# Second differential attention: two score maps computed together, bias as two fp32r parts

### What does this kernel compute?

```python
def diff_attention(q, k, v, positions, rel_bias, lam):
    ...
        rel = positions[:, None, :] - pblk[:, :, None]
        bias = rel_bias[t5_bidirectional_bucket(rel)]
        bias = jnp.transpose(bias, (0, 3, 1, 2)).astype(jnp.float32)
        s1 = jnp.einsum('bhqd,bhkd->bhqk', qblk[0], k[0]).astype(jnp.float32) * scale + bias
        s2 = jnp.einsum('bhqd,bhkd->bhqk', qblk[1], k[1]).astype(jnp.float32) * scale + bias
        attn = jax.nn.softmax(s1, axis=-1) - lam * jax.nn.softmax(s2, axis=-1)
        return jnp.einsum('bhqk,bhkv->bhqv', attn.astype(vh.dtype), vh)
```

### Which lines change?

The two maps of a step go to two banks of their own, (0, 1) for even and (2, 3) for odd steps, in place of the halves of one of three banks. Both products over channels are issued one behind the other, on rows 0 to 63 and 64 to 127 of the array, with no wait between. The bias is added by fp32r matmuls of its high and its low part with an fp32r identity. VectorE makes these parts during the first feed-forward part (8 operations of 128x512 and a copy of the identity). Scores of step t now wait for the exponentials of step t - 2; before, of step t - 3.

```diff
--- before.py
+++ after.py
@@ -220,6 +220,10 @@
         FNR = area(0, D)
 
         SGB = area(4096, KT, 2, T)
+        DIFF_BANKS = ((0, 1), (2, 3))
+        ID_R2 = part("ident_r2", arena_at, 14336, P)[:, :]
+        BIAS_PARTS = [part(f"bias_{n}", arena_at, o, 4 * TT * T)[:, :].rearrange("p (h t k) -> p h t k", h=4, t=TT)
+                      for n, o in (("high", 14464), ("low", 0))]
         QT2, KT2, V2 = area(8192, 4, T), area(9216, 4, T), area(10240, TT, HALF)
         CS = area(11264, TT, 2 * T)
         CC = area(12288, 2, P)
@@ -880,7 +884,7 @@
                         act.wait_ge(sem("four_sb"), 4)
                         act.wait_ge(sem("four_mm"), 4)
                     for c in range(2):
-                        ins = f(PD[b][:, c, :], PS[:, b, c * T:(c + 1) * T], ACT.Exp,
+                        ins = f(PD[b][:, c, :], PS[:, DIFF_BANKS[t % 2][c], 0:T], ACT.Exp,
                                 bias=ST[:, 16 + 2 * b + c:17 + 2 * b + c],
                                 accum_out=ST[:, 22 + 2 * b + c:23 + 2 * b + c])
                     ins.then_inc(sem("diff_exp"), 1)
@@ -1335,17 +1339,23 @@
             pe.wait_ge(sem("four_sb"), 4)
             mm(PS[:, 7, 0:1], ones[0:1, :], ST[0:1, 79:80], start=True, stop=True).then_inc(sem("lam_mm"), 1)
 
-            def scores(t, c):
-                h, qt, bank = t // 2, t % 2, PS[:, t % 3, c * T:(c + 1) * T]
-                mm(bank, QT2[DH * c:DH * c + DH, h, qt * P:(qt + 1) * P], KT2[DH * c:DH * c + DH, h, :],
-                   start=True, stop=False)
-                return mm(bank, ident, BIAS2[:, h, qt, :], start=False, stop=True)
-
+            def two_scores(t):
+
+                h, qt, into = t // 2, t % 2, [PS[:, b, 0:T] for b in DIFF_BANKS[t % 2]]
+                if t >= 2:
+                    pe.wait_ge(sem("diff_exp"), t - 1)
+                for c in range(2):
+                    o = slice(DH * c, DH * (c + 1))
+                    mm(into[c], QT2[o, h, qt * P:(qt + 1) * P], KT2[o, h, :], start=True, stop=False)
+                for c in range(2):
+                    for n, bias in enumerate(BIAS_PARTS):
+                        ins = mm(into[c], ID_R2, bias[:, h, qt, :], start=False, stop=n == 1)
+                ins.then_inc(sem("diff_mm"), 1)
+
+            pe.wait_ge(sem("bias_parts"), 1)
             for t in range(8 + 3):
                 if t < 8:
-                    if t >= 3:
-                        pe.wait_ge(sem("diff_exp"), t - 2)
-                    scores(t, 0).then_inc(sem("diff_first_mm"), 1)
+                    two_scores(t)
                 if t >= 3:
                     s = t - 3
                     pe.wait_ge(sem("diff_turned_sb"), s + 1)
@@ -1353,9 +1363,6 @@
                         ins = mm(PS[:, 4 + s % 2, (s // 2) * P:(s // 2 + 1) * P], PT2[:, s % 2, kt * P:(kt + 1) * P],
                                  V2[:, kt, (s // 2) * P:(s // 2 + 1) * P], start=kt == 0, stop=kt == 1)
                     ins.then_inc(sem("diff_mixed"), 1)
-                if t < 8:
-                    pe.wait_ge(sem("diff_first_mm"), t + 1)
-                    scores(t, 1).then_inc(sem("diff_mm"), 1)
                 if 2 <= t < 10:
                     s = t - 2
                     pe.wait_ge(sem("diff_norm"), s + 1)
@@ -1798,7 +1805,14 @@
                 post_norm_rows(1, GGF, tt)
                 norm_rows(2, tt)
             norm_columns(2, VC[:, R_F1:R_F1 + 8], None)
-            copy_units(m1[0], m2[0])
+            for h in range(4):
+                copy_units(m1[0] + 10 + h if h else m1[0], m1[0] + 11 + h)
+                high, low = BIAS_PARTS
+                link(v.tensor_copy(high[:, h], BIAS2[:, h]))
+                ins = v.tensor_tensor(low[:, h], BIAS2[:, h], high[:, h], ALU.subtract)
+            link(ins)
+            v.tensor_copy(ID_R2, ident).then_inc(sem("bias_parts"), 1)
+            copy_units(m1[0] + 14, m2[0])
             split_until(down_done[0] - 1)
             norm(3, VC[:, R_MN:R_MN + 8], None, add_result(0.5, 2, "piece_mm", down_done[0]))
             copy_units(m2[0], mv[0])
@@ -1825,7 +1839,8 @@
                     b = t % 3
                     m = ST[:, 16 + 2 * b:18 + 2 * b]
                     dve.wait_ge(sem("diff_mm"), t + 1)
-                    link(v.tensor_reduce(m, PS[:, b, :].rearrange("p (c k) -> p c k", c=2), AX, ALU.max))
+                    b0 = DIFF_BANKS[t % 2][0]
+                    link(v.tensor_reduce(m, PS[:, b0:b0 + 2, 0:T], AX, ALU.max))
                     v.tensor_scalar(m, m, -1.0, None, ALU.mult).then_inc(sem("diff_max"), 1)
                 if t >= 1:
                     s = t - 1
```

### Where does the old version spend its time?

One profiled execution on the slowest core, in us unless ns is written; L12 is line 12 of the kernel. 1 busy time (PEld: TensorE's weight loads), 2 busy tenths in 40 slices (PEclk: granted clock), 3 DMA queues, 4 the chain that ended last, 5 costly groups with the idle time before them and its releaser, 6 DMA issues. The chain is left out here.

```text
span 1792.3 us, 27779 instructions
## 1 busy us (share of the span) xinstructions
PE 1497.0 (84%) x10967; PEld 903.3 (50%) x10968; DVE 697.8 (39%) x1305; ACT 420.5 (23%) x754; POOL 24.4 (1%) x48
## 2 busy tenths in 40 slices
PE   3997888878698898679977656659999899999998
PEld 1984622222232233123322111139998769889996
DVE  3634433232324223222422222155554544445554
ACT  2534400000000000000100000034443435244443
POOL 2000100000000000000000000000000000000000
PEclk9998889999899999889998888879999899999999
DMA  9757559999999989999999999964445621244460
GB/s 357 299 212 269 251 235 407 428 429 431 428 423 428 430 349 401 419 428 429 393 429 429 430 426 430 431 261 181 149 188 211 250 94 48 74 173 189 162 236 26
DMA packets 53873, 549.51 MB, mean 307 GB/s; under 512 B 4417, under 2 KB 5194, under 8 KB 41386
## 3 DMA queue, kind: packets, MB, share of 16 engines
q1 hardware_dynamic: 51240, 542.66, 73.0%
q0 software_dynamic: 1744, 3.53, 0.6%
q10 hardware_dynamic: 690, 0.48, 0.1%
HBM read 545.59 MB, written 1.07 MB: 305 GB/s over the span
## 5 line engine op out<-in xcount | busy, mean ns | idle before, releaser
L1187 PE MATMUL PS<-ring,HT 128*32 128x512 f32 x3008 | 373.3, 644 | 37.0 <-DMA ring<-in_w_gate_up 30.0
L1423 DVE TENSOR_TENSOR weights_low<-ring,weights_high 128x1024 fp32r<-128x1024 f32 x204 | 248.3, 1223 | 202.3 <-ACT weights_high L650 202.2
L916 PE MATMUL PS<-ht_high,weights_high 128*128 128x256 f32 x1024 | 293.8, 287 | 7.7 <-DVE weights_low L1423 5.2
L917 PE MATMUL PS<-ht_low,weights_high 128*128 128x256 f32 x1024 | 292.9, 286 | 0.0
L918 PE MATMUL PS<-ht_high,weights_low 128*128 128x256 f32 x1024 | 292.7, 286 | 0.0
L1187 PEld LDWEIGHTS PS<-ring,HT 128*32 128x32 f32 x3008 | 97.4, 117 | 290.6 <-issue 249.5
L650 ACT ACTIVATE weights_high<-ring 128x1024 fp32r<-128x1024 f32 x204 | 213.8, 1055 | 103.5 <-PE PS L918 98.8
L1745 DVE TENSOR_SCALAR arena<-PS 128x256 f32<-128x256 f32 x47 | 19.9, 424 | 555.0 <-PE PS L1187 555.0
L916 PEld LDWEIGHTS PS<-ht_high,weights_high 128*128 128x128 f32 x1024 | 200.0, 195 | 9.8 <-issue 9.7
L917 PEld LDWEIGHTS PS<-ht_low,weights_high 128*128 128x128 f32 x1024 | 200.0, 195 | 0.1
L918 PEld LDWEIGHTS PS<-ht_high,weights_low 128*128 128x128 f32 x1024 | 199.8, 195 | 0.0
(11 more groups left out here) (247 smaller groups left out, 1348.2 us busy)
## 6 DMA issues: line engine op xcount, KB each, us to landing
ring<-in_w_gate_up SPq DMA_DIRECT2D x64, 4096.0 KB, 26.5
ring<-in_w_down SPq DMA_DIRECT2D x32, 4096.0 KB, 29.9
ring<-in_w_in SPq DMA_DIRECT2D x7, 4096.0 KB, 13.6
ring<-in_w_ada SPq DMA_DIRECT2D x6, 4096.0 KB, 14.9
ring<-in_ffn_wg SPq DMA_DIRECT2D x4, 4096.0 KB, 14.1
ring<-in_ffn_wu SPq DMA_DIRECT2D x4, 4096.0 KB, 18.7
ring<-in_ffn_wd SPq DMA_DIRECT2D x4, 4096.0 KB, 14.0
ring<-in_w_out SPq DMA_DIRECT2D x2, 4096.0 KB, 13.7
```

The source lines that it names most:

```text
L916: mm(out_, lhs[0], rhs[0], start=first, stop=False, **kw)
L917: mm(out_, lhs[0], rhs[1], start=False, stop=False, **kw)
L1187: ins = mm(PS[CH * t:CH * (t + 1), c % INL, :].rearrange("p (u n) -> p u n", u=2), XTE[b][c % INL][:, KT // 2 * half + k, :], w[:, k, :, q ...
L1423: v.tensor_tensor(low, w, high, ALU.subtract).then_inc(sem("split_low"), 1)
```

### What were the times without the change?

| what | before |
|---|---|
| median of 3 runs | 1793.24 us (1792.71 to 1795.72) |
| the profiled execution | 1794.43 us, span 1792.3 us |
| TensorE busy (PE) | 1497.0 us (84%) |
| VectorE busy (DVE) | 697.8 us (39%) |
| ScalarE busy (ACT) | 420.5 us (23%) |
| the attention, 1458.5 to 1487.5 us | PE busy 26.79 us of 29.00, DVE 18.26, ACT 14.53 |
| 1210 to 1260 us, products of the first feed-forward part | PE busy 50.00 us of 50.00, DVE 26.11 |

### What did the forecast say?

TensorE was taken to bound the second block's attention. 1793.24 us less 6.3 for shorter steps, plus 0.6 for the clock, with 0 for VectorE's extra work, gave 1787.5 us, range 1785.0 to 1791.0.

### Did it help?

Change in run time: -0.35%.

| what | before | after |
|---|---|---|
| median of 7 runs each | 1793.24 us (1790.46 to 1796.34) | 1786.97 us (1784.75 to 1789.85) |
| ratio, with 95% interval | | 0.9965 (0.9952 to 0.9978) |
| the profiled execution | 1794.43 us, span 1792.3 us | 1789.85 us, span 1787.7 us |
| attention, first score to the first weight product behind it | 28.65 us (1458.48 to 1487.13) | 24.11 us (1461.17 to 1485.28) |

What follows compares the result with a forecast made beforehand.

Steps and rivals of the forecast that it cites:

- The step: Second block's attention: TensorE's step shrinks from 3.18 to 1.93 us, equal to VectorE's, so 2.1 us a step was taken.
- The start: Attention's start gains little: first maximum waits for VectorE's weight splits until 1462.51, step 2's scores for exponentials until about 1464.4.
- The price of the clock: TensorE idles about 3 us before step 2; a clock dip in the attention costs 1 to 3 us, 0.6 on average.
- Step 7's reduction: Last steps of the attention: this reduction starts at about 1476 instead of 1482.37, 6.3 us earlier.
- The part behind the attention: The tail of 5.1 us stays; behind it TensorE runs without gaps, so the gain reaches the end.
- The extra work on VectorE: Feed-forward part: about 5 us more work fits where VectorE is busy 26 us of 50; cost taken as 0.
- The way to end slower: Idle before step 2 halves the attention's clock, steps exceed 3 us, a weight split is delayed: 1798 us; slower 0.03.

### Why was the prediction right?

The forecast was 1787.5 us (1785.0 to 1791.0), faster with a chance of 0.78; measured were 1786.97 us against 1793.24, ratio 0.9965 (0.9952 to 0.9978).

**The main cause.** TensorE's work set the step of the attention, and the change cut it from 3.18 to 1.96 us in the steady steps. In the profiled executions the attention shrank from 28.65 to 24.11 us. The larger share comes from the two products over 64 channels, which are neighbours now and sit on different rows of the array: the pair takes the 0.63 us that each took alone. With this layout alone and the bias still in fp32, the step was 2.35 us (0.83 of the 1.22 us that a step gained), the attention 25.51 us and the time 1788.21 us, ratio 0.9968 (0.9949 to 0.9987). The bias in fp32r brings the other 0.39 us of a step (0.67 us for four matmuls instead of 1.06 for two). With all matmuls, banks and waits of the change, but the bias matmuls of the first map issued between the two products, the time was 1805.97 us, slower than before. Of the 19 us between that kernel and the change the order itself has the smaller part: with one more fp32 matmul of 128x256 in each step the clock stayed at 1.00, and less that matmul a step with the products apart comes to 2.78 us, 0.8 more than side by side, which is some 6.5 us in eight steps (estimates from that trace). The rest went with a granted clock of 0.50 from the third step to the end of the attention. The Trainium skill, in "TensorE: Matmul & The Clock Gate", Part 3, says that matmuls on different row groups of the array run concurrently and span about the time of one; the 0.63 us for both agree.

**The step, forecast at 2.1 us.** It is 1.96 us in the steady steps. TensorE was put at 1.93 us and has 1.97 (0.63 + 0.67 + 0.45 + 0.22); VectorE was put at 1.93 us and is busy for 1.93 (1478.55 to 1480.48). I had added a margin for handing over between the two engines, and the waits overlapped so well that none was needed. The first block's attention, with the same pair of products and the same kind of fp32r matmuls, was the right row to take the price from: 1.25 us forecast for the scores, 1.30 measured.

**The start, said to gain little.** The forecast had the first maximum wait for VectorE's weight splits as before, and the scores of step 2 for the first exponentials. Both came so: the scores of step 2 were forecast 5.9 us behind the first score and came after 6.0, and the first maximum came 4.0 us behind it, as before.

**The price of the clock, forecast at 0.6 us on average.** This term was mis-sized, though its mechanism was named. TensorE waited 3.34 us ahead of step 2, and the clock stood at 0.50 to 0.56 in the next 6 us. With that wait filled by seven matmuls of no use the clock stayed at 1.00 and the attention took 21.85 instead of 24.11 us: the fall cost 2.3 us. Step 7's reduction came 4.6 us earlier, counted from the first score (19.34 us behind it, 23.89 before), where the sum had 6.3 less 0.6 = 5.7: 1.7 us too little for the clock, and 0.6 us won back by steps shorter than forecast.

**The part behind the attention, forecast as unchanged.** It gained. Before, the clock stood at 0.66 in the 4.5 us from 1487.5 us on, behind the idle tail of the attention; after, it stood at 1.00 there, and the products up to the branch matmuls took 47.0 instead of 48.5 us. So the two errors, 1.7 us too little for the clock in the attention and 1.5 us of gain left out behind it, nearly cancel: the mechanism of the gain was right, but that the total came within 1 us of the forecast is in part luck. Why the clock survives the tail now is open. TensorE is busy 3.06 of 5.1 us in the tail before and 3.40 of 5.0 after, and no run changed the tail alone. The clock stood at 1.00 behind the tail also in the traces with the layout alone, with the filled wait, and with the products apart and one more matmul a step.

**The extra work on VectorE, forecast at 0.** Right: the stretch from the transposes ahead of the first feed-forward part to the first score is 259.67 us before and 259.70 after, for 4.7 us of work that VectorE did in time it had idled.

**The way to end slower.** I had given a clock at half for the whole attention as the strongest rival, with 1798 us, and slower a chance of 0.03. The change escaped it in all seven executions (none above 1789.85 us), but two relatives did not. The kernel before with nothing but its bias added by the fp32r parts took 1801.69 us, and its trace kept 0.50 from about 8 us into the attention on; two of its eight executions took only 1790.48 and 1792.00 us, so the same kernel does not end the same way each time. The change with the bias matmuls of the first map between the two products took 1805.97 us. So what I called a remote case was near: with the pair side by side the clock came back to 1.00 after about 6 us, and with the products apart it didn't come back in 35 us.

### What carries over to other kernels?

Two fp32 matmuls over 64 rows each are worth issuing as neighbours on different halves of the array, into banks of their own: here the second one was free (0.63 us for both). No run put both into one bank, so what the banks have in it is not shown. A change that makes TensorE's work lighter needs a look at the granted clock behind it: adding the bias by fp32r parts, with nothing else changed, saved work and made the kernel slower (ratio 1.0033), and one superfluous matmul a step kept the clock at 1.00 in the profiled execution where it had stood at half. Look at the spread of the executions too: one trace shows only one of the ways in which such a kernel runs. Where a short stage idles TensorE for some microseconds, price the fall of the clock in the stage that follows and not only the idle time.

### What did the runs show of the hardware?

**The clock can stay at 1.2 GHz while TensorE is busy.** With the bias matmuls of the first map between the two products the windows of 3 us from 1466 to 1493 us show TensorE busy 3.00 of 3.00 us and a granted clock of 0.50. In the kernel before with only the fp32r bias parts added it even fell to 0.50 in a stretch in which TensorE had been busy 2.88 and 2.62 of 3.00 us. One fp32 matmul of 128x256 more in each step, with the products still apart, kept it at 1.00 in the profiled execution. The Trainium skill, in "TensorE: Matmul & The Clock Gate", Part 1, says that the gate has two levels and that a hardware monitor sets them by how busy TensorE has been. The two levels agree with 0.50 and 1.00 here. Busy time as the profile counts it does not decide it here: at equal busy time one kernel ran at 0.50 and the other at 1.00. What the monitor counts instead, these runs don't show.

**A matmul over 64 rows between others costs more than its columns.** Before, products and bias matmuls in turn took 0.63 us each, while fp32 matmuls of the same 256 columns one behind the other on all rows took 0.43 us (1.06 us for the two bias matmuls when they were neighbours, with 0.63 in the one that follows the products, and 0.43 for the extra matmul behind the transposes).
